# The modulation blocks of the projection stage: asked for by GpSimd's queue instead of SyncE's

## The chip, the cores and the metric

The kernel runs on one core of one Trainium2 chip. The metric is the device time of one launch in microseconds (us). Engines: PE is TensorE (the matmuls), ACT is ScalarE, DVE is VectorE, POOL is GpSimd, SP is SyncE, which here does nothing but wait on semaphores and issue DMAs. Each engine works through its own list of instructions strictly in order; they meet only through semaphores. A DMA is issued by an engine (SP or POOL in this kernel) and moved by the core's 16 DMA engines.

## The reference, cut to what matters

One inference step of a two-layer model, for 128 context tokens and 512 latent tokens of width 1024, in float32. What is computed in each layer:

```python
mod = silu(c) @ w_mod[layer] + b_mod[layer]            # 1024 -> 6 * 1024, for c_ctx and for c
sh1, sc1, g1, sh2, sc2, g2 = split(mod, 6)
h    = rms_norm(x, norm1_w) * (1 + sc1) + sh1
proj = h @ w_in                                        # 1024 -> 2304: q k v, rq rk rv, two gates, fx
mixed = concat(attention(q, k, v), retention(rq, rk, rv, gates), fourier(fx)) @ w_out
x = x + g1 * mixed
h2 = rms_norm(x, norm2_w) * (1 + sc2) + sh2
x = x + g2 * conv_ffn(h2, w_up, conv_w, conv_b, w_down)
```

and at the end a final RMSNorm of x. q and k are RMS-normed per head (hence the powers below). The part that matters here is the first line: of the 1024 x 6144 matrix `w_mod[layer]`, the last four 1024-wide column groups (g1, sh2, sc2, g2) are multiplied during the projection stage, in the shadow of `h @ w_in`.

## The kernel before, in words

All matmuls run on PE in float32 split into a leading and a trailing part, so each weight tile is staged (`w_stage`), split by ACT into `w_hi` (L1396) and by DVE into `w_lo` (L1826), and multiplied three times. Weights are cut in "units" of 256 columns, 48 a layer. SP issues a unit as two halves of two 256 KB DMAs (`weights`, L455); a half waits until the split of the same half of the unit before is done (semaphore `w_split`), because `w_stage` has one place for each half.

The projection stage of layer L is the loop over units 0 to 7 in PE's list and the "gate" part behind it. Unit u has two jobs, t = 0 and 1; write j = 2u + t. Into these jobs PE takes the **modulation blocks**: 32 blocks a layer, n = 0 to 31, each 128 x 1024 of `w_mod` (512 KB; rows of 4 KB for each partition). They go through `m_stage`, which has two places, block n into place n % 2. `mod_tiles(L, n)` on PE waits for block n's landing (`m_landed`), does 8 small matmuls on it (L562, silu_c is the stationary side, 128 x 256 the moving one), adds 1 to `m_used`, and does the same for block n + 1. It stands behind job j = 1 to 12 with blocks 2(j-1) and 2(j-1)+1, behind j = 14 and 15 with blocks 24 to 27, and twice in the gate part with blocks 28 to 31. Block n may be asked for when block n - 2 has been used: `mod_tile(L, n)` (L469) waits for `m_used` to reach 32L + n + 1, the semaphore having started at 2.

In SP's list the blocks stand between the weights: blocks 0 and 1 after unit 1 and after the first normalised activations exist (`h_ok`); then the cached keys, values and states; then for u = 0 to 7 the weights of unit u + 2 followed by blocks 4u + 2 to 4u + 5. After u = 2 stands the copy of x to memory (`x_keep`, L506, 2.5 MB). So SP waits for `m_used` with weights and the x copy queued behind it, and the other way round.

POOL's list in the projection stage has only the powers (x to -0.5, L2603) for the norms of q0, q1, q2, q3 and k (one behind each of the jobs j = 2 to 6), and then for the retention outputs r0 to r3. Each waits for DVE (`v_ok`) and is waited for by PE (`rs_ok`). Later POOL adds up softmax tiles, computes the powers n2a, n2b and, at the end of the layer, n1a and n1b. In layer 0 it also issues 16 DMAs of 512 KB for the next layer's first modulation columns (`m_next`, L2614).

Of the kernel before, what the change touches and what calls it, by code (L numbers as in the profile page):

```python
# [21 lines left out]
D = 1024  # L22
KD = D // P
# [34 lines left out]
H0 = 64  # L58
# [3 lines left out]
MT = KD * MOD_ROUNDS  # L62
V_SH1, V_SC1, V_G1, V_SH2, V_SC2, V_G2 = range(6)
# [37 lines left out]
def program(nc, x_prompt, x_sample, c, cache_k, cache_v, state_ret, c_ctx, w_mod, b_mod, norm1_w, w_in,  # L101
# [9 lines left out]
    with ExitStack() as ctx:  # L111
# [178 lines left out]
        first_sums = sem("first_sums")  # L290
# [145 lines left out]
        @block.sync  # L436
        def _(sp):
            sp.dma_start(const[:, 0:CONST_A], const_d[:, 0:CONST_A]).then_inc(loads, 16)
            sp.dma_start(rows[:, 0, :], x_prompt[0]).then_inc(row_in, 16)
            sp.dma_start(rows[:, 1:NT, :], x_sample[0].rearrange("(t p) n -> p t n", p=P)).then_inc(row_in, 16)  # L440

            def first_weights(b):

                if b >= 2:
                    sp.wait_ge(first_sums, b - 1)
                for i, v in enumerate((V_SC1, V_SH1)):
                    at = D * v + 256 * b
                    sp.dma_start(m_first[:, b % 2, i, :, :], w_mod_v[0, :, :, at:at + 256]).then_inc(first_in[b], 16)  # L448

            def weights(L, u, srcs):  # L450

                for h in range(2):
                    sp.wait_ge(w_split, JOBS * L + 2 * u + h + 1)
                    for dst, src in srcs(h):
                        ins = sp.dma_start(dst, src)  # L455
                        ins.then_inc(w_landed[h], 16)

            def stage(h, at, k, cols=256):
                return w_stage[:, h, cols * at:cols * (at + k)].rearrange("p (k n) -> p k n", k=k)

            def square_unit(w, L, col, k=8):
                def srcs(h):
                    n = min(4, k - 4 * h) // 2
                    return [(stage(h, n * b, n), w(L, slice(4 * h + n * b, 4 * h + n * b + n), col)) for b in range(2)]
                return srcs

            def mod_tile(L, n):

                sp.wait_ge(m_used, MT * L + n + 1)  # L469
                col = D * (V_G1 + n // KD)  # L470
                sp.dma_start(m_stage[:, n % 2, :], w_mod_v[L, :, n % KD, col:col + D]).then_inc(m_landed[n % 2], 16)

            def unit_in(L, u):
                if u != U_DFT:
                    weights(L, u, square_unit(lambda l, ks, c0: w_in_v[l, :, ks, c0:c0 + 256], L, IN_COLS[u]))
                else:
                    weights(L, u, lambda h: [(w_stage[:, h, 512 * b:512 * b + 512],
                                              dft_d[:, 1024 * h + 512 * b:1024 * h + 512 * b + 512]) for b in range(2)])

            first_weights(0)  # L480
            unit_in(0, 0)
            for b in range(1, 4):
                first_weights(b)

            for L in range(DEPTH):
                unit_in(L, 1)
                if L < 1:
                    sp.dma_start(const[:, CONST_A:NCONST], const_d[:, CONST_A:NCONST]).then_inc(const_in, 16)

                sp.wait_ge(first_sums, 4)  # L490
                sp.wait_ge(h_ok, KD * L + H0 + 1)
                mod_tile(L, 0)
                mod_tile(L, 1)

                sp.wait_ge(h_ok, KD * L + H0 + KD)
                sp.dma_start(k_past[:, :, :], cache_k[0, L].rearrange("(t p) g d -> p t (g d)", p=P)).then_inc(kv_in, 16)
                sp.dma_start(v_all[:, 10:14, :], cache_v[0, L].rearrange("(t p) g d -> p t (g d)", p=P)).then_inc(kv_in, 16)
                for e in range(2):
                    sp.dma_start(ret_s0[HD * e:HD * e + HD, :, :, :].rearrange("p r t v -> p (r t) v"),
                                 state_ret[0, L].rearrange("r (t e) d v -> e d (r t) v", e=2)[e]).then_inc(s0_in, 16)  # L500
                for u in range(8):
                    unit_in(L, u + 2)
                    for n in range(4 * u + 2, min(4 * u + 6, MT)):
                        mod_tile(L, n)
                    if u == 2:
                        sp.dma_start(x_keep, x[:, :, :]).then_inc(x_saved, 16)  # L506
                for n in range(4):
                    weights(L, U_OUT + n, square_unit(lambda l, ks, c0: w_out_v[l, :, ks, c0:c0 + 256], L, 256 * n))
                    if n == 0:

                        sp.wait_ge(o_ps, 4 * L + 4)
                        sp.wait_ge(x_saved, 16 * L + 16)
                        sp.dma_start(x[:, 0:4, :], x_keep[:, 0:4, :]).then_inc(x_back, 16)
                    if n == 1:

                        sp.wait_ge(tot_done, 4 * L + 4)
                        sp.dma_start(x[:, 4:8, :], x_keep[:, 4:8, :]).then_inc(x_back2, 16)
                first = 0
                for n, up, down in zip(CHUNKS, U_UP, U_DOWN):
                    with sp.Fori(0, n // 2) as i:  # L520
                        for s in range(2):
                            col = 256 * i + P * (first + s)
                            for h in range(2):
                                sp.wait_ge(w_split, JOBS * L + 4 * i + 2 * (up + s) + h + 1)

                                v = w_up_v.rearrange("l p k (g n) -> l p k g n", g=2)
                                sp.dma_start(w_stage[:, h, :].rearrange("p (k g n) -> p k g n", k=4, g=2)[:, :, 0, :],
                                             v[L, :, 4 * h:4 * h + 4, 0, bass.ds(col, P)]).then_inc(w_landed[h], 16)
                                sp.dma_start(w_stage[:, h, :].rearrange("p (k g n) -> p k g n", k=4, g=2)[:, :, 1, :],
                                             v[L, :, 4 * h:4 * h + 4, 1, bass.ds(col, P)]).then_inc(w_landed[h], 16)  # L530
                    with sp.Fori(0, 2) as i:
                        for s in range(2):
                            weights(L, down + 2 * i + s,
                                    square_unit(lambda l, ks, c0: w_down_v[l, :, slice(ks.start + first, ks.stop + first), bass.ds(c0, 256)],
                                                L, 512 * i + 256 * s, k=n))
                    first += n
                if L < 1:
                    unit_in(1, 0)

            sp.wait_ge(sq_used, KD + NSQ * DEPTH)  # L540
            sp.dma_start(new_k[0].rearrange("l p g d -> p l (g d)"), k_out[:, :, :]).then_inc(stored, 16)
            sp.dma_start(new_v[0].rearrange("l p g d -> p l (g d)"), v_out[:, :, :]).then_inc(stored, 16)
            for e in range(2):
                sp.dma_start(new_s[0].rearrange("l r (t e) d v -> e d (l r t) v", e=2)[e],
                             s_out[HD * e:HD * e + HD].rearrange("p l r t v -> p (l r t) v")).then_inc(stored, 16)

            sp.wait_ge(y_first_out, 4)
            sp.dma_start(y_prompt[0], rows[:, 0, :]).then_inc(stored, 16)
            sp.dma_start(y_sample[0, 0:P, :], rows[:, 1, :]).then_inc(stored, 16)
            for n in range(KD // 2):  # L550
                cols = slice(256 * n, 256 * n + 256)
                sp.wait_ge(y_even_out, n + 1)
                sp.wait_ge(y_odd_out, n + 1)
                sp.dma_start(y_sample[0, P:LAT].rearrange("(t p) n -> p t n", p=P)[:, :, cols], rows[:, 2:NT, cols]).then_inc(stored, 16)
            sp.wait_ge(stored, 16 * (4 + 2 + KD // 2))
# [2003 lines left out]
        def _(pool):  # L2559
# [14 lines left out]
                pool.dma_start(conv_rows[:, l, 3, :], conv_b[l].rearrange("(r n) -> r n", n=P)).then_inc(loads_late, 16)  # L2574
            pool.wait_ge(v_first, 1)
            pool.tensor_tensor(rstd[:, 0:NT], vsum[:, 0:NT], half[:, 0:NT], ALU.pow).then_inc(first_rs, 1)
            for L in range(DEPTH):
                for name, n in RS_USE.items():
                    if name == "r3":

                        pool.wait_ge(o_ps, 4 * L + 4)
                        pool.wait_ge(kp_ok, L + 1)
                        pool.sem_inc(kx_turn, 1)
                        pool.tensor_copy(kx[0:HD, :, :], kp[0:HD, :, :]).then_inc(kx_ok, 1)
# [111 lines left out]
```

## Time and profile before

| | |
|---|---|
| three timed runs | 1744.11, 1745.47 and 1751.04 us (median 1745.47) |
| profiled execution, its span (first to last instruction) | 1748.9 us; no separate time is recorded for it |
| mean granted TensorE clock | 0.990 of full |
| busy: PE, DVE, ACT, POOL | 96%, 55%, 34%, 9% of the span |
| modulation blocks in `m_stage` | 64 DMAs of 512 KB on SP's queue, median 4.6 us from issue to landing |
| blocks in `m_next` | 16 DMAs of 512 KB on POOL's queue, median 5.4 us |
| projection stage | layer 0 about 57 to 226 us, layer 1 about 911 to 1072 us |

How to read it: the times in rows are microseconds from the start of the span. A row of a timeline merges equal instructions that follow one another; the brackets give the idle time of that engine just before and what ended it. SPq is SP's DMA issuing. "Granted clock" is the share of full clock that TensorE was given in a stretch (0.5 is 1.2 GHz, 1 is 2.4 GHz). PE is the engine that is nearly always busy, so a change can pay only by a PE gap that it closes or a slow PE stretch that it removes, and can cost only by a PE gap that it opens.

### The profile page before, as it was taken

How to read it: one execution, taken by the hardware profiler on the slowest of the kernel's cores; microseconds unless marked ns; L12 is line 12 of the kernel's file. 1: busy time of each engine (PE TensorE's matmuls, PEld its weight loads, DVE VectorE, ACT ScalarE, POOL GpSimd, SP SyncE). 2: the span in 40 equal slices, each digit the busy share in tenths (PEclk: the TensorE clock that was granted, in tenths of full speed). 3: DMA queues.
4: the chain of work that ended last, by engine and by line, in shares of the span. 5: the costliest groups of instructions: out<-in, count | busy, mean ns of one | idle time of the engine just before them, and what ended most of it. 6: DMA issues, size and time to landing. Idle time of an engine off the chain costs nothing.

```text
span 1748.9 us, 30714 instructions
## 1 busy us (share of the span) xinstructions
PE 1679.6 (96%) x11901; PEld 1530.4 (88%) x11901; DVE 961.2 (55%) x1444; ACT 591.4 (34%) x1062; POOL 163.1 (9%) x140
## 2 busy tenths in 40 slices
PE   6998999999999999999999899999999999999998
PEld 4787786399999999999997788747999999999997
DVE  4234546856754664366563255687576456535554
ACT  4413236525422331233252132553443133213322
POOL 2010005700000000000001000362000000000000
PEclk9899999999999999999999999999999999999999
DMA  9553511033233224122234543102222322322222
GB/s 322 183 174 110 189 48 55 1 103 95 80 116 121 72 78 139 49 73 84 84 102 150 183 143 121 55 1 69 60 71 62 94 62 73 96 72 70 74 73 73
DMA packets 174340, 169.58 MB, mean 97 GB/s; under 512 B 10382, under 2 KB 160996, under 8 KB 173344
## 3 DMA queue, kind: packets, MB, share of 16 engines
q1 hardware_dynamic: 171456, 159.55, 29.1%
q0 software_dynamic: 2784, 8.65, 1.4%
q8 instruction: 68, 1.11, 0.3%
q14 instruction: 32, 0.26, 0.0%
HBM read 159.78 MB, written 8.39 MB: 96 GB/s over the span
## 4 chain that ended last, share of the span: by engine, by line
PE 83%; DVE 8%; ACT 3%; issue 2%; DMA 2%; SPq 1%; DVEq 0%; ACTq 0%; POOLq 0%; POOL 0%
PE psum L562 82%; DMA m_stage<-in_w_mod_dram 1%; DVE mx L2124 1%; DMA m_first<-in_w_mod_dram 1%; SPq L455 1%; ACT w_hi L1396 1%; ACT hf L1699 1%; DVE r_bc L2141 1%; DVE w_lo L1826 0%; DVE nbx L2136 0%; DVE cv L2438 0%; DVE cv L2436 0%; SPq L448 0%; DVE act_lo L2110 0%; DVE o_raw L2148 0%
## 5 line engine op out<-in xcount | busy, mean ns | idle before, releaser
L562 PE MATMUL psum<-act_hi,w_hi 128*128 128x320 f32 x2048 | 499.1, 314 | 8.6 <-DVE act_lo L2159 4.2
L562 PE MATMUL psum<-act_hi,w_lo 128*128 128x320 f32 x2048 | 491.9, 310 | 0.0
L562 PE MATMUL psum<-act_lo,w_hi 128*128 128x320 f32 x2048 | 491.7, 310 | 0.0
L562 PEld LDWEIGHTS psum<-act_hi,w_hi 128*128 128x128 f32 x2048 | 348.7, 189 | 19.9 <-issue 12.0
L562 PEld LDWEIGHTS psum<-act_lo,w_hi 128*128 128x128 f32 x2048 | 350.4, 189 | 0.0
L562 PEld LDWEIGHTS psum<-act_hi,w_lo 128*128 128x128 f32 x2048 | 349.9, 189 | 0.0
L1396 ACT ACTIVATE w_hi<-w_stage 128x1024 fp32r<-128x1024 f32 x186 | 187.4, 1047 | 191.5 <-PE psum L562 131.6
L1826 DVE TENSOR_TENSOR w_lo<-w_stage,w_hi 128x1024 fp32r<-128x1024 f32 x192 | 227.4, 1222 | 33.2 <-ACT w_hi L1396 26.8
L562 PE MATMUL psum<-g_hi,w_hi 128*128 128x320 f32 x704 | 172.5, 311 | 5.3 <-DVE g_lo L2444 5.3
L562 PE MATMUL psum<-g_hi,w_lo 128*128 128x320 f32 x704 | 171.3, 310 | 0.0
L562 PE MATMUL psum<-g_lo,w_hi 128*128 128x320 f32 x704 | 171.2, 310 | 0.0
L2434 DVE TENSOR_SCALAR cv<-u_sb,conv_l 128x641 f32<-128x641 f32 x88 | 53.9, 613 | 162.7 <-ACTq L1751 162.4
L2603 POOL TENSOR_TENSOR rstd<-vsum,half 128x10 f32<-128x10 f32 (+1 forms) x18 | 26.4, 1468 | 1159.9 <-DVEq L1820 1159.9
L562 PEld LDWEIGHTS psum<-g_hi,w_hi 128*128 128x128 f32 x704 | 120.7, 189 | 7.4 <-DVE g_lo L2444 6.6
L562 PEld LDWEIGHTS psum<-g_lo,w_hi 128*128 128x128 f32 x704 | 121.1, 189 | 0.0
L562 PEld LDWEIGHTS psum<-g_hi,w_lo 128*128 128x128 f32 x704 | 120.9, 189 | 0.0
L1747 ACT ACTIVATE u_sb<-psum 128x128 f32<-128x128 f32 x84 | 22.6, 269 | 251.1 <-PE psum L562 250.3
L2296 DVE SCALAR_TENSOR_TENSOR x<-psum,mod,x 128x128 f32 (+2 forms) x96 | 36.3, 433 | 107.2 <-PE psum L562 107.0
L2438 DVE SCALAR_TENSOR_TENSOR cv<-u_sb,conv_l,cv 128x641 f32<-128x641 f32 x88 | 78.1, 887 | 12.3 <-DVE cv L2436 8.3
L2436 DVE SCALAR_TENSOR_TENSOR cv<-u_sb,conv_l,cv 128x641 f32<-128x641 f32 x88 | 78.1, 887 | 12.2 <-DVE cv L2434 6.2
L2595 POOL TENSOR_TENSOR x<-x,pt 128x512 f32<-128x512 f32 x60 | 78.8, 1340 | 18.0 <-ACT pt L1602 18.0
L1757 ACT ACTIVATE g_hi<-gf 128x640 f32 (+1 forms) x44 | 32.5, 739 | 136.1 <-DVE gf L2442 136.1
(277 smaller groups left out, 1960.2 us busy)
## 6 DMA issues: line engine op xcount, KB each, us to landing
w_stage<-in_w_up_dram SPq DMA_DIRECT2D x176, 256.0 KB, 3.8
m_stage<-in_w_mod_dram SPq DMA_DIRECT2D x64, 512.0 KB, 4.6
w_stage<-in_w_down_dram SPq DMA_DIRECT2D x80, 256.0 KB, 3.2
w_stage<-in_w_in_dram SPq DMA_DIRECT2D x72, 256.0 KB, 5.6
m_first<-in_w_mod_dram SPq DMA_DIRECT2D x8, 1024.0 KB, 11.3
w_stage<-in_w_out_dram SPq DMA_DIRECT2D x32, 256.0 KB, 3.8
m_next<-in_w_mod_dram POOLq DMA_DIRECT2D x16, 512.0 KB, 5.4
x_keep<-x SPq DMA_DIRECT2D x2, 2560.0 KB, 12.0
```

What stands on the lines that cost most here:

```text
L455: ins = sp.dma_start(dst, src)
L562: return pe.matmul(out, lhs, rhs, start=start, stop=stop, skip_group_check=True)
L1396: act.activation(w_hi[:, u % 2, 1024 * h:1024 * h + 1024], w_stage[:, h, :], ACT.Copy).then_inc(w_hi_ok, 1)
L1747: act.activation(u_sb[:, t, 1:1 + CTX], psum[:, a, 0:CTX], ACT.Copy)
L1757: act.activation(g_hi[:, 2 * i + s, :], gf[:, :], ACT.Copy).then_inc(g_hi_ok, 1)
L1826: dve.tensor_tensor(w_lo[:, u % 2, cols], w_stage[:, h, :], w_hi[:, u % 2, cols].bitcast(F32), ALU.subtract).then_inc(w_split, 1)
L2296: ins = dve.scalar_tensor_tensor(x[:, m, lo:hi], src, mod[:, gains + m, g:g + 1], x[:, m, lo:hi], ALU.mult, ALU.add)
L2434: chain.link(dve.tensor_scalar(cv[:, t, c1], u_sb[:, t, c1], conv_l[:, 1, bass.ds(tile, 1)], conv_l[:, 3, bass.ds(tile, 1)], ALU.mult, ALU ...
L2436: chain.link(dve.scalar_tensor_tensor(cv[:, t, c1], u_sb[:, t, 0:1 + TOK], conv_l[:, 0, bass.ds(tile, 1)], cv[:, t, c1], ALU.mult, ALU.add))
L2438: tell(dve.scalar_tensor_tensor(cv[:, t, c1], u_sb[:, t, 2:3 + TOK], conv_l[:, 2, bass.ds(tile, 1)], cv[:, t, c1], ALU.mult, ALU.add), cv_ok)
L2595: pool.tensor_tensor(total, pt[:, e, 0, :] if t == 1 else total, pt[:, e, t % 3, :], ALU.add).then_inc(p_added, 1)
L2603: pool.tensor_tensor(dst, vsum[:, at:at + w], half[:, at:at + w], ALU.pow).then_inc(rs_ok, 1)
```

## The change

The function `mod_tile` moves from SP's list to POOL's, and with it all 64 block DMAs. On SP the waits for `m_used` and the block DMAs are gone; weights, caches and the copy of x keep their order. On POOL, blocks 0 and 1 are asked for at the head of each layer's list, behind `first_sums` and `h_ok` (in layer 1 that is after the power n1b of layer 0); blocks 2 and 3 before the power q0, 4 and 5 before q1, 6 and 7 before q2, 8 and 9 before q3, 10 and 11 before k, and blocks 12 to 31 all before r0.

```diff
--- before.py
+++ after.py
@@ -464,12 +464,6 @@
                     return [(stage(h, n * b, n), w(L, slice(4 * h + n * b, 4 * h + n * b + n), col)) for b in range(2)]
                 return srcs
 
-            def mod_tile(L, n):
-
-                sp.wait_ge(m_used, MT * L + n + 1)
-                col = D * (V_G1 + n // KD)
-                sp.dma_start(m_stage[:, n % 2, :], w_mod_v[L, :, n % KD, col:col + D]).then_inc(m_landed[n % 2], 16)
-
             def unit_in(L, u):
                 if u != U_DFT:
                     weights(L, u, square_unit(lambda l, ks, c0: w_in_v[l, :, ks, c0:c0 + 256], L, IN_COLS[u]))
@@ -486,11 +480,6 @@
                 unit_in(L, 1)
                 if L < 1:
                     sp.dma_start(const[:, CONST_A:NCONST], const_d[:, CONST_A:NCONST]).then_inc(const_in, 16)
-
-                sp.wait_ge(first_sums, 4)
-                sp.wait_ge(h_ok, KD * L + H0 + 1)
-                mod_tile(L, 0)
-                mod_tile(L, 1)
 
                 sp.wait_ge(h_ok, KD * L + H0 + KD)
                 sp.dma_start(k_past[:, :, :], cache_k[0, L].rearrange("(t p) g d -> p t (g d)", p=P)).then_inc(kv_in, 16)
@@ -500,8 +489,6 @@
                                  state_ret[0, L].rearrange("r (t e) d v -> e d (r t) v", e=2)[e]).then_inc(s0_in, 16)
                 for u in range(8):
                     unit_in(L, u + 2)
-                    for n in range(4 * u + 2, min(4 * u + 6, MT)):
-                        mod_tile(L, n)
                     if u == 2:
                         sp.dma_start(x_keep, x[:, :, :]).then_inc(x_saved, 16)
                 for n in range(4):
@@ -2574,8 +2561,21 @@
                 pool.dma_start(conv_rows[:, l, 3, :], conv_b[l].rearrange("(r n) -> r n", n=P)).then_inc(loads_late, 16)
             pool.wait_ge(v_first, 1)
             pool.tensor_tensor(rstd[:, 0:NT], vsum[:, 0:NT], half[:, 0:NT], ALU.pow).then_inc(first_rs, 1)
+
+            def mod_tile(L, n):
+
+                pool.wait_ge(m_used, MT * L + n + 1)
+                col = D * (V_G1 + n // KD)
+                pool.dma_start(m_stage[:, n % 2, :], w_mod_v[L, :, n % KD, col:col + D]).then_inc(m_landed[n % 2], 16)
+
             for L in range(DEPTH):
+                pool.wait_ge(first_sums, 4)
+                pool.wait_ge(h_ok, KD * L + H0 + 1)
+                mod_tile(L, 0)
+                mod_tile(L, 1)
                 for name, n in RS_USE.items():
+                    for tile in {"q0": (2, 3), "q1": (4, 5), "q2": (6, 7), "q3": (8, 9), "k": (10, 11), "r0": range(12, MT)}.get(name, ()):
+                        mod_tile(L, tile)
                     if name == "r3":
 
                         pool.wait_ge(o_ps, 4 * L + 4)
```

## Rows read from the trace of the kernel before

**Rows 1.** The page: span.

```profile
span 1748.9 us, 30714 instructions
```

**Rows 2.** Chain of waits, layer 0: start us, us, what held the chain.

```profile
61.39 7.23 DMA m_stage<-in_w_mod_dram
```

**Rows 3.** Timeline of PE: products on modulation blocks; start us, us, [idle before <-releaser].

```profile
67.35 1.08 PE L562 MATMUL psum<-m_stage,silu_c 128*32 128x256 f32 x8 [2.57 <-DMA m_stage<-in_w_mod_dram]
...
68.67 1.08 PE L562 MATMUL psum<-m_stage,silu_c 128*32 128x256 f32 x8 [0.23 <-DMA m_stage<-in_w_mod_dram]
...
176.52 0.64 PE L562 MATMUL psum<-m_stage,silu_c 128*32 128x256 f32 x8 [0.37 <-DMA m_stage<-in_w_mod_dram]
...
177.78 0.64 PE L562 MATMUL psum<-m_stage,silu_c 128*32 128x256 f32 x8 [0.62 <-DMA m_stage<-in_w_mod_dram]
...
209.86 1.07 PE L562 MATMUL psum<-m_stage,silu_c 128*32 128x256 f32 x16
...
910.07 1.07 PE L562 MATMUL psum<-m_stage,silu_c 128*32 128x256 f32 x16
...
919.35 0.64 PE L562 MATMUL psum<-m_stage,silu_c 128*32 128x256 f32 x8 [0.75 <-DMA m_stage<-in_w_mod_dram]
...
920.57 0.64 PE L562 MATMUL psum<-m_stage,silu_c 128*32 128x256 f32 x8 [0.59 <-DMA m_stage<-in_w_mod_dram]
...
929.50 1.07 PE L562 MATMUL psum<-m_stage,silu_c 128*32 128x256 f32 x16
```

**Rows 4.** Busy by stretch: PE, PEld, DVE, ACT, POOL; granted clock, DMA share, GB/s.

```profile
67.30:69.80 2.50, 2.22 (x17) 0.53 (x17) 0.40 (x1) 0.00 (x0) 0.00 (x0) 0.50 0.20 41
69.80:81.50 11.70, 11.70 (x59) 11.51 (x60) 0.17 (x1) 0.71 (x1) 1.96 (x1) 0.68 0.54 175
...
921.20:929.50 8.30, 8.30 (x60) 8.11 (x58) 0.17 (x1) 0.70 (x1) 1.96 (x1) 1.00 0.75 248
```

**Rows 5.** Timeline of SP's DMA issues; for a merged row, the first start.

```profile
56.88 3.96 SPq L455 DMA_DIRECT2D w_stage<-in_w_in_dram  x4
60.88 9.26 SPq L471 DMA_DIRECT2D m_stage<-in_w_mod_dram  x4
...
118.64 0.43 SPq L506 DMA_DIRECT2D x_keep<-x  x1
...
172.73 0.80 SPq L471 DMA_DIRECT2D m_stage<-in_w_mod_dram  x2
...
204.81 0.82 SPq L471 DMA_DIRECT2D m_stage<-in_w_mod_dram  x2
```

**Rows 6.** Timeline of GpSimd (POOL).

```profile
242.62 1.96 POOL L2603 TENSOR_TENSOR rstd<-vsum,half 128x10 f32<-128x10 f32 x1 [120.94 <-DVEq L1820]
...
897.13 0.85 POOL L2603 TENSOR_TENSOR rstd<-vsum,half 128x3 f32<-128x3 f32 x1 [16.20 <-DVEq L1820]
922.76 1.96 POOL L2603 TENSOR_TENSOR q_rs<-vsum,half 128x10 f32<-128x10 f32 x1 [24.78 <-DVEq L1820]
```

**Rows 7.** Modulation blocks, SP's queue, issues at 60-62 and 172-174 us.

```profile
DMA to landing us min/median/max: 6.4/6.8/7.2
...
DMA to landing us min/median/max: 3.8/4.2/4.6
```

**Rows 8.** Next-layer blocks, GpSimd's queue: all sixteen, then the four issued at 501-503 us.

```profile
L2614 POOL DMA_DIRECT2D m_next<-in_w_mod_dram x16: 537/540/639, 430.3 to 663.3; - x16
...
DMA to landing us min/median/max: 4.2/5.4/6.6
```

**Rows 9.** Waits, 40 to 260 us: us in total, times, longest.

```profile
ACT w_hi L1396 <- DMA w_stage<-in_dft_dram: 14.7, 1, 14.7
```

**Rows 10.** Timeline of VectorE: splits of two halves of a unit.

```profile
87.79 2.36 DVE L1826 TENSOR_TENSOR w_lo<-w_stage,w_hi 128x1024 fp32r<-128x1024 f32 x2
...
204.28 2.36 DVE L1826 TENSOR_TENSOR w_lo<-w_stage,w_hi 128x1024 fp32r<-128x1024 f32 x2
```

**Rows 11.** The page, DMA issues: KB each, median us to landing.

```profile
x_keep<-x SPq DMA_DIRECT2D x2, 2560.0 KB, 12.0
```

## The prediction

> **What bounds the kernel now.** The page comes first: the span is 1748.9 us [rows 1], and PE is busy for 96% of it, so only PE gaps and slow PE stretches are to be won. The page gives no time of the profiled execution beside its span; the sum below is made against 1748.9 and its difference is carried to the median of the timed runs, 1745.47, which is 3.4 us lower. Next the chain of waits over the projection stage of layer 0: among long PE pieces it has one long DMA piece, a modulation block asked for at 61.39 and waited for 7.23 us [rows 2]. Third, PE's timeline at the products on these blocks, because only there does the change act on PE: the brackets show waits of 2.57 and 0.23 us (blocks 2 and 3) and 0.37 and 0.62 us (blocks 20 and 21) in layer 0, and 0.75 and 0.59 us (blocks 2 and 3) in layer 1 [rows 3]; layer 1's blocks 20 and 21 repeat layer 0's. Every other pair follows on the work before it without an idle bracket. Fourth, the stretches with their granted clock: after the 2.57 us wait PE ran at 0.50 until 69.8 and at 0.68 on average until 81.5, while the same job in layer 1 had 1.00 and took 8.30 us in place of 11.70 [rows 4]. So the block wait of layer 0 is followed by half clock (1.2 GHz), the shorter waits of layer 1 are not. Last the two queues: SP asks for blocks 2 and 3 only at 60.88, behind four weight DMAs that began at 56.88 [rows 5].
>
> **What goes away.** Blocks 2 and 3 of layer 0 may be asked for when blocks 0 and 1 have been used, some 57.1 and 57.5 us (SP was then at its cached keys and weights). POOL waits there for nothing else, so it asks 3.5 us earlier. PE wants block 2 at 67.35 - 2.57 = 64.8, 7.6 us after that. The slowest landing in the crowded stretch on SP's queue took 7.2 us [rows 7], so both waits should go: in layer 0, 2.57 + 0.23 = 2.8. Layer 1: blocks 0 and 1 end their products at 910.07 + 1.07 = 911.1, PE wants block 2 at 918.6, again 7.5 us later; 0.75 + 0.59 = 1.3 goes, and 0.2 more since two products that follow each other at once take 1.07 and not twice 0.64 [rows 3]: 1.5.
>
> The clock: with the products and the job behind them at full clock, layer 0 needs 1.07 + 8.30 = 9.4 us from the moment PE wants block 2 to the end of that job, as against 81.5 - 64.8 = 16.7 now. That is 7.3 in all: 2.8 waiting and 4.5 half clock. I take the full 7.3, since layer 1 kept its clock through 1.3 us of waiting in the same place; the lower end is 2.8.
>
> **What is added.** POOL spends 0.54 us on issuing a block [rows 8], SP about 0.4 (two in 0.80) [rows 5]. From issue, SP's quiet pair lands after 3.8 and 4.6 us [rows 7]; POOL's four land after 4.2 at the least, 5.4 in the median and 6.6 at the most, each behind the one before [rows 8], so about 4.2 and 5.0 for the first two. Counted from the issue of the first, a pair is there after 3.8 and 5.0 on SP, after 4.2 and 5.5 on POOL. That matters where a pair has no spare:
> - Blocks 20, 21. Issued at 172.73 [rows 5] and already late. The second decides: 0.45 later, in two layers 0.9. From below it could be 0 or a gain, as SP's DFT weights no longer come right behind; from above 1.0 each.
> - Blocks 4, 5. New: they stand behind the power q0. Layer 1: power from 922.76 for 1.96 us [rows 6], so asked at 924.75, there at 928.95 and 930.25; wanted at 929.50 and half a microsecond later, 930.0 [rows 3]. 0.25, and the same in layer 0 once its clock is full: 0.5. Ends 0 and 2.
> - Blocks 26, 27. Asked at 204.81 [rows 5], there at 209.0 and 210.3, wanted at 209.86 and 210.4 [rows 3]: just in time when alone. But SP is now free to ask for unit 9's weights as soon as unit 8 is split, from 204.28 + 1.2 = 205.5 [rows 10], which is no longer held back by blocks 26 to 29. A pair behind 1 MB of weights waited 2.8 (blocks 2 and 3 above). I take 0.7 a layer, nearer to the quiet row because the pair is asked for first: 1.4. Ends 0 and 5.6 for both layers.
>
> Costed at nothing: POOL's own time, 64 x 0.54 = 35 us, lies in its idle stretches; no power comes later, since blocks 12 to 31 are asked for by 217.5 and r0's power starts at 242.62 [rows 6], and for q0 to k the blocks to be waited for have been used before DVE has the sums ready. If that cover were gone, PE would wait for the power. Blocks 0 and 1 of layer 1 come behind n1b's power, at 898.0, and are wanted at 910.07 [rows 3, 6]: 12 us against 5.5. SP's weights come earlier, and ACT's waits for them, 14.7 us for the DFT table [rows 9], shrink; but no PE gap of 0.3 us or more in the stage is a wait for a split, so that gains nothing. The copy of x moves from 118.64 [rows 5] to behind unit 4's weights, after the split that starts at 87.79 [rows 10], and takes 12.0 us [rows 11], so to about 102; blocks 8 and 9 are asked for in that time with some 7.5 us of room. 0 taken, 2.8 a layer at most.
>
> Sum: - 7.3 - 1.5 + 0.9 + 0.5 + 1.4 = - 6.0. The profiled span would be 1742.9, the median 1745.5 - 6.0 = **1739.5 us**.
>
> The Trainium skill speaks against the change in "SBUF — State Buffer", section "SBUF: two separate sides": a DMA of GpSimd's queue has its descriptors written by GpSimd, which certain VectorE operations lock out of a shared port, so the transfer waits; it advises SyncE's or ScalarE's queue. The next section's figures are some 620 ns alone and 3100 ns beside such an operation; at 2.5 us for six pairs the sum would be 9 us on the slower side. This case's sixteen DMAs of that queue, issued beside VectorE's work, took 537 to 639 ns to issue [rows 8], which bears no sign of it.
>
> **The rivals.**
> - A. The waits of blocks 2 and 3 go, but the half clock after them stays in layer 0, because the many small products and the start-up before them also count. For it: 0.50 begins with the products, which barely load PE. Against: layer 1. Price: - 2.8 - 1.5 + 0.9 + 0.25 + 1.4 = - 1.8, so 1743.7.
> - B. Nothing is won at blocks 2 and 3, since the same 2 MB (four weight DMAs, two blocks) must pass the same 16 DMA engines between 57 and 68 us whichever queue asks. Then - 6.0 falls to + 2.8 (the costs alone): 1748.3. Against it: the blocks' 1 MB would be served beside the weights, not after them. The skill's "DMA: Bandwidth & Descriptors", section "Issuing engines are not separate DMA queues", says as much: several issuers save only issuing time. By that rule alone the sum would be B's.
> - C, the slower side. SP's weights, no longer held back, meet the blocks that have no spare, in the last third of the stage: at blocks 26 and 27 PE waits as long as at 2 and 3 now, 2.8, and half clock follows, 4.5. 7.3 a layer in place of 0.7 adds 13.2: 1752.7. It decides once the waits opened, with their slow stretches, exceed the 8.8 us that are won; at a second such pair (28 and 29) the time would be 1767. Against: weights leave SP 0.7 us behind the pair, not 4 us ahead.
> - D. GpSimd's descriptors are delayed by VectorE, as the skill's first rule has it. In rows: by half a w_lo split, the longest VectorE operation there (2.36 for two, 1.2 each) [rows 10], at the three pairs without spare in two layers: 6 x 1.2 = 7.2 in the worst case: 1746.7.
>
> **Chances.** Forecast 0.47, A 0.24, B 0.12, C 0.10 (of it 0.04 with a second pair), D 0.07. The forecast's own range is 1735 to 1743: its unknown costs at their low ends give 2.8 less, 1736.7, and a half-clock stretch or two of the kernel may come or go. The range of all, 1735 to 1750, leaves out C and the best of the forecast. About 0.5%, or 8.7 us, is what a measurement can tell from no change. Faster by that is below 1736.8: 0.12, the lower part of the forecast. Slower is above 1754.2: 0.05, C with more than one pair. The rest, 0.83, is within 0.5%.
>
> **What would show it.** In the profile after: blocks 2 and 3 issued by POOL at about 57.2, no idle bracket on their products in either layer, and granted clock 1.00 until the products of blocks 4 and 5, about 7 us earlier than now (A: bracket gone, clock 0.5; B: bracket of 2 us or more). Brackets of about 0.8 and 0.6 at blocks 20 and 21, some tenths at 5 and 27; more than 2 us at 26 to 29 is C. Weight DMAs of unit 9 at 205.5 less the shift. Issues above 0.7 us on POOL, or landings above 6 us away from SP's traffic, are D. A power on POOL that starts later against the job that feeds it would prove the order on POOL misread, and with it the sum.

## The result, and the profile after

The changed kernel took 1755.37 us in the median of nine runs (1752.57 to 1759.39), the kernel before 1750.82 in nine runs of the same group (1744.11 to 1755.06; the three runs that the prediction started from are among them). The ratio on record is 1.0045 (95% interval 1.0027 to 1.0063), so it is slower by 0.45%, some 8 us. This ratio is not the quotient of the two medians, which lie only 4.6 us apart (0.26%); all ratios below are of the same kind. A second group gave 1.0051 (1.0026 to 1.0075). The forecast was 6.0 us faster. The amount is inside what the prediction called no change, but the direction is wrong, since both intervals lie wholly above 1. Of the 15.9 us between the forecast 1739.5 and the measured 1755.37, 5.4 are the kernel before itself, whose median rose from 1745.47 to 1750.82 with the six further runs.

The page of the changed kernel: span; busy time of each engine; the blocks with their median landing.

```profile
span 1752.1 us, 30714 instructions
...
PE 1677.9 (96%) x11901; PEld 1528.7 (87%) x11901; DVE 959.7 (55%) x1444; ACT 589.6 (34%) x1062; POOL 199.4 (11%) x204
...
m_stage<-in_w_mod_dram POOLq DMA_DIRECT2D x64, 512.0 KB, 4.7
```

The span is 3.2 us above [rows 1]; this one execution took 1753.87 us, among the quicker of the nine. The blocks have moved to GpSimd's queue and land after 4.7 us in the median, as good as the 4.6 before. What the change did is therefore not visible in the averages. PE's timeline shows it, at the products on the blocks (start us, us, idle before in brackets):

```profile
63.94 1.25 PE L549 MATMUL psum<-m_stage,silu_c 128*32 128x256 f32 x16
...
77.26 1.08 PE L549 MATMUL psum<-m_stage,silu_c 128*32 128x256 f32 x8 [3.72 <-DMA m_stage<-in_w_mod_dram]
78.55 1.08 PE L549 MATMUL psum<-m_stage,silu_c 128*32 128x256 f32 x8 [0.21 <-DMA m_stage<-in_w_mod_dram]
...
176.10 0.64 PE L549 MATMUL psum<-m_stage,silu_c 128*32 128x256 f32 x8 [1.62 <-DMA m_stage<-in_w_mod_dram]
177.34 0.64 PE L549 MATMUL psum<-m_stage,silu_c 128*32 128x256 f32 x8 [0.60 <-DMA m_stage<-in_w_mod_dram]
...
212.08 0.64 PE L549 MATMUL psum<-m_stage,silu_c 128*32 128x256 f32 x8 [0.72 <-DMA m_stage<-in_w_mod_dram]
...
928.35 0.64 PE L549 MATMUL psum<-m_stage,silu_c 128*32 128x256 f32 x8 [1.49 <-DMA m_stage<-in_w_mod_dram]
929.61 0.64 PE L549 MATMUL psum<-m_stage,silu_c 128*32 128x256 f32 x8 [0.62 <-DMA m_stage<-in_w_mod_dram]
...
1026.80 0.64 PE L549 MATMUL psum<-m_stage,silu_c 128*32 128x256 f32 x8 [1.65 <-DMA m_stage<-in_w_mod_dram]
1028.07 1.01 PE L549 MATMUL psum<-m_stage,silu_c 128*32 128x256 f32 x8 [0.63 <-DMA m_stage<-in_w_mod_dram]
```

Read against [rows 3]: the waits at blocks 2 and 3 are gone (the row at 63.94), as forecast. Two new ones stand at blocks 4 and 5, 3.72 and 0.21 us in layer 0, 1.49 and 0.62 in layer 1. Blocks 20 and 21 wait 1.62 and 0.60 (before: 0.37 and 0.62), and layer 1 repeats it. Block 27 waits 0.72, and 0.82 in layer 1. All block waits of the two layers added up: 6.1 us before, 12.1 after.

The granted clock (PE, PEld, DVE, ACT, POOL busy; then clock, DMA share, GB/s), first five rows of the changed kernel, then one of the kernel before:

```profile
57.00:66.00 9.00, 9.00 (x72) 7.95 (x71) 0.01 (x1) 1.97 (x3) 0.73 (x2) 1.00 0.75 238
77.00:86.00 9.00, 8.02 (x35) 5.24 (x36) 1.55 (x3) 2.71 (x3) 3.07 (x3) 0.50 0.09 17
178.00:182.00 4.00, 4.00 (x22) 4.00 (x23) 3.01 (x3) 0.00 (x0) 0.53 (x1) 0.57 0.78 250
930.00:943.00 13.00, 12.49 (x88) 10.74 (x80) 4.61 (x6) 3.50 (x4) 3.07 (x3) 0.87 0.61 205
1028.00:1032.00 4.00, 3.93 (x24) 3.15 (x25) 1.59 (x2) 0.00 (x0) 0.83 (x2) 0.57 0.57 171
...
178.00:182.00 4.00, 4.00 (x39) 3.65 (x32) 0.82 (x1) 0.99 (x1) 0.00 (x0) 1.00 0.96 338
```

Full clock now lasts to block 4, where it did not before [rows 4], but the half clock (1.2 GHz) has only moved: it lasts 10.2 us, from 75.9 (within the 3.72 us wait) to 86.1, as it lasted 10.2 us from 67.0 before. New are stretches of 3.4 us behind the waits at blocks 20 and 21 of either layer and one of 3.4 us from 932.6, behind blocks 4 and 5 of layer 1 (0.57 and 0.87 are means of rows that are partly half clock). Not every stretch has a block wait ahead of it: the kernel before has one of 3.4 us from 135.3, the changed kernel one from 1000.9, and at neither does PE wait for a block.

What this adds up to can be read from the length of the two stages, from the first products on blocks (56.47 and 910.07 before, 55.71 and 908.98 after) to the end of the last, here the kernel before and then the changed one:

```profile
224.75 1.07 PE L562 MATMUL psum<-m_stage,silu_c 128*32 128x256 f32 x16
1071.35 1.07 PE L562 MATMUL psum<-m_stage,silu_c 128*32 128x256 f32 x16
...
226.46 1.07 PE L549 MATMUL psum<-m_stage,silu_c 128*32 128x256 f32 x16
1077.32 1.07 PE L549 MATMUL psum<-m_stage,silu_c 128*32 128x256 f32 x16
```

Both stages together took 331.7 us before and 341.2 after, 9.5 us more. The waits account for 6.0. Half clock in the stages went from 13.7 us to 23.9; such a stretch costs about half its length (the job of 8.30 us took 11.70 at a mean clock of 0.68 [rows 4]), so some 5 us more, part of it inside the waits. Outside the two stages this one profile is 6.3 us shorter than the one before, which is why the spans differ by 3.2 only; two stretches of half clock fewer there (10 us in all in place of 17) are some 3.4 of it, and the rest was not traced.

Why blocks 4 and 5 are so late is in the chain of waits of layer 0 (start us, us, what held the chain; SP's weights, ACT's split, VectorE's sums, POOL's power, POOL's issue, and, behind a landing of 7.18 us, PE):

```profile
58.77 7.44 DMA w_stage<-in_w_in_dram
...
66.23 1.07 ACT w_hi L1383
...
68.47 0.17 DVE vsum L1927
...
68.77 1.99 POOL q_rs L2603
70.76 0.56 POOL m_stage L2569
...
78.55 3.32 PE psum L549 x18
```

It is a ring through five engines. Unit 2's weights land late, because the blocks 2 and 3 now share the DMA engines with them (their second half was being split at 65.4 before, their first at 62.3; now 66.2 and 64.9). ACT and VectorE split the weights first and form q0's sums after that; in the kernel before, the split was done in time and the sums (72.01) waited 4.31 us for PE. So q0's power starts at 68.77, 3.6 us after block 3's products in place of 2.6. (The 2.6 was measured while PE ran at half clock; in layer 1, at full clock, it is 2.6 in place of 1.6.) This distance is what counts, because at full clock PE wants block 4 some 8.3 us after block 3's products, and blocks 4 and 5 stand behind the power:

```profile
56.68 1.05 POOL L2569 DMA_DIRECT2D m_stage<-in_w_mod_dram  x2 [8.58 <-PE psum L549]
...
70.72 1.12 POOL L2569 DMA_DIRECT2D m_stage<-in_w_mod_dram  x2
...
171.32 1.76 POOL L2569 DMA_DIRECT2D m_stage<-in_w_mod_dram  x2 [14.05 <-PE psum L549]
```

They leave at 70.72 although their places have been free since 64.6 and 65.2. Then they meet unit 3's weights, which SP may now ask for as soon as unit 2 is split (67.24 to 69.45), so that they take long:

```profile
DMA to landing us min/median/max: 6.5/6.8/7.2
```

### The profile page after: what moved, and what is told of

Its sections match the earlier page's. It is cut to its first block, busy times and chain, and to the rows that moved or that the text cites. A ratio compares the mean times of both kernels' runs of the same rounds, so it can differ in the third digit from the quotient of the medians.

```text
span 1752.1 us, 30714 instructions
## 1 busy us (share of the span) xinstructions
PE 1677.9 (96%) x11901; PEld 1528.7 (87%) x11901; DVE 959.7 (55%) x1444; ACT 589.6 (34%) x1062; POOL 199.4 (11%) x204
## 4 chain that ended last, share of the span: by engine, by line
PE 81%; DVE 8%; DMA 3%; ACT 3%; issue 3%; SPq 1%; POOL 1%; DVEq 0%; ACTq 0%; POOLq 0%
PE psum L549 80%; DMA m_stage<-in_w_mod_dram 2%; DVE mx L2111 1%; DMA w_stage<-in_w_in_dram 1%; ACT w_hi L1383 1%; DMA m_first<-in_w_mod_dram 1%; ACT hf L1686 1%; SPq L455 1%; DVE r_bc L2128 1%; DVE w_lo L1813 0%; DVE cv L2425 0%; DVE cv L2423 0%; SPq L448 0%; DVE nbx L2123 0%; DVE o_raw L2135 0%
## 5 line engine op out<-in xcount | busy, mean ns | idle before, releaser
L2423 DVE SCALAR_TENSOR_TENSOR cv<-u_sb,conv_l,cv 128x641 f32<-128x641 f32 x88 | 78.1, 888 | 12.1 <-DVE cv L2421 6.2
```

The costliest lines, as they stand in the source:

```text
L2423: chain.link(dve.scalar_tensor_tensor(cv[:, t, c1], u_sb[:, t, 0:1 + TOK], conv_l[:, 0, bass.ds(tile, 1)], cv[:, t, c1], ALU.mult, ALU.add))
```

## The experiments

Ratios are to the kernel before on the same chip, with 95% intervals. Two theories for the loss stood at the start. ORDER: a block behind a power on POOL's in-order list leaves too late. TRAFFIC: SP's weights, no longer held back, compete with blocks that have no spare. A third, LOCK, is about block 20 alone: certain VectorE copies hold up POOL's issuing of a DMA.

**e1_early: blocks one power earlier.** (Blocks 4 and 5 before q0's power, 6 and 7 before q1's, and so on.)

```diff
-for tile in {"q0": (2, 3), "q1": (4, 5), "q2": (6, 7), "q3": (8, 9), "k": (10, 11), "r0": range(12, MT)}...
+for tile in {"q0": (2, 3, 4, 5), "q1": (6, 7), "q2": (8, 9), "q3": (10, 11), "k": (12, 13), "r0": range(14, MT)}...
```

> Blocks 4 to 13 are asked for one power earlier (4 and 5 before q0's power, and so on); all else as in the changed kernel, whose ratio to the kernel before is 1.0045. Theory ORDER (the loss comes from blocks 4 and 5 standing behind q0's power): POOL asks for blocks 4 and 5 within 1 us of the use of 2 and 3 (4.5 us after now in layer 1, 6.1 in layer 0), the waits of 3.72 and 0.21 us (layer 0) and 1.49 and 0.62 (layer 1) go, with layer 0's half clock behind them; 6 us from the waits and up to 4 from the clock: ratio 0.998 to 1.001. Theory TRAFFIC (the weights that SP now asks for early hold the blocks up): the blocks still meet unit 3's weights, land after 6.5 us and more, but they now have 12 us in layer 0 and 9 in layer 1, so little would be left here either; the waits at 20 and 21 (2.2 us a layer) and at 27 (0.8) stay under both. Theory QUEUE (POOL's queue is slow in itself): ratio stays above 1.003.

Measured: 1.0006 (0.9993 to 1.0020). Products on blocks 4 and 5, both layers:

```profile
73.65 1.07 PE L549 MATMUL psum<-m_stage,silu_c 128*32 128x256 f32 x16
...
923.29 1.07 PE L549 MATMUL psum<-m_stage,silu_c 128*32 128x256 f32 x16
```

No bracket is left at blocks 2 to 5, and no half clock stands between 57 and 90 us in layer 0. The edit gives back 0.4%, nearly all of the loss, as ORDER said; TRAFFIC too expected little to be left here, so this run alone does not part the two. It does not bring the kernel measurably below the one before: the waits at blocks 20, 21 and 27 remain (6.8 us with layer 1's), with stretches of half clock behind 20 and 21, and about cancel what blocks 2 and 3 won. Block 9 of layer 0 waits 0.51, which was not expected.

**e2_hold: SP keeps its waits, the blocks stay on POOL.**

```diff
                     unit_in(L, u + 2)
+                    for n in range(4 * u + 2, min(4 * u + 6, MT)):
+                        hold(L, n)        # sp.wait_ge(m_used, MT * L + n + 1)
```

> The block DMAs stay on POOL as in the changed kernel, but SP keeps its waits for the use of the blocks at the old places, so weights and the x copy leave when they did before. TRAFFIC: blocks 4 and 5 land after about 4.5 and 5 us in place of 6.5 and 7.2, the waits at 4 and 5 fall by 2 us in layer 0 and 1.3 in layer 1, the one at block 27 (0.8) goes; ratio about 1.001. ORDER: the asking for 4 and 5 stays behind q0's power, the wait in layer 0 stays at 1.5 us or more; ratio 1.002 to 1.004. The wait at block 20 (1.62) does not move under either.

Measured: 1.0124 (1.0099 to 1.0149), far worse than either theory said. At blocks 4 and 5 of layer 0 the wait did fall, to 0.34 and 0.59, further than ORDER allowed; in layer 1 it stayed (1.73 and 0.66). The fall cannot be put down to the edit: the unaltered changed kernel, profiled again, waited 0.64 there (after_again below). But see SP and PE at blocks 20 and 21:

```profile
174.47 1.76 SPq L455 DMA_DIRECT2D w_stage<-in_dft_dram  x4
```

```profile
180.54 0.64 PE L554 MATMUL psum<-m_stage,silu_c 128*32 128x256 f32 x8 [3.19 <-DMA m_stage<-in_w_mod_dram]
183.76 1.08 PE L554 MATMUL psum<-m_stage,silu_c 128*32 128x256 f32 x8 [2.59 <-DMA m_stage<-in_w_mod_dram]
```

SP's wait for the use of the same blocks ends at the same moment as POOL's, so the DFT weights begin to leave while POOL is still issuing block 20 (from 174.19) and before it comes to block 21 (175.4); the two landed after 6.3 and 8.3 us. Blocks 12 and 13 met the x copy: it left at 117.15, the two only at 120.53, behind the power of k, and they landed after 8.8 and 9.9 us (waits 1.08 and 1.03 us). All block waits: 19.6 us. In the kernel before, the same releases happened, but with the block first in the same queue, and the pair landed after 3.8 and 4.6 us [rows 7] though the DFT weights (from 173.58) came right behind it. So the old waits on SP were no burden: the queue's order kept the urgent transfer ahead. TRAFFIC is real, but its worst case is not an early weight, it is a weight released together with the block from another queue.

**e3_first_pair: only blocks 2 and 3 on POOL, all else as before.**

```diff
-                        mod_tile(L, n)                      # SP, in its old place
+                        if n not in (2, 3):
+                            mod_tile(L, n)
...
+                    for tile in {"q0": (2, 3)}.get(name, ()):   # POOL, own semaphores m_soft
+                        mod_tile(L, tile)
```

> The kernel before, with blocks 2 and 3 of each layer alone asked for by POOL (own semaphores for them), all others by SP as before. The half of the prediction that forecast a gain, alone: the waits 2.57 + 0.23 and 0.75 + 0.59 us go and layer 0 keeps full clock: 8.8 us less at most, ratio 0.995; 4.3 us less if the half clock stays or moves to the next gap, ratio 0.9975. If the early blocks only push unit 2's weights back, and with them q0's sums and power, nothing is late behind that, since blocks 4 and 5 stay on SP. Rival (the same bytes pass the same DMA engines anyway): ratio 1.000.

Measured: 0.9966 (0.9950 to 0.9981), and 0.9966 (0.9955 to 0.9977) in the run e3_again. Products of blocks 2 to 5 in layer 0 and the stretch behind:

```profile
67.80 1.07 PE L565 MATMUL psum<-m_stage,silu_c 128*32 128x256 f32 x16
77.15 1.07 PE L565 MATMUL psum<-m_stage,silu_c 128*32 128x256 f32 x16
...
66.00:80.00 14.00, 13.48 (x114) 11.80 (x112) 2.70 (x4) 4.72 (x6) 2.21 (x2) 1.00 0.70 227
```

No waits, full clock. Some 6 us faster: the forecast's gain exists, at two thirds of the 8.8 us (the first interval is 3.3 to 8.7 us, so the 8.8 lie at its edge). Rival B's 1.000 is excluded. The block waits that remain in both layers are 2.3 us, all at 20 and 21.

**e4_two_source: VectorE's copies of the keys in another form.**

```diff
-dve.tensor_copy(kp[0:HD, g, :], k2[0:HD, :])
-chain.link(dve.tensor_copy(k2_hi[:, :], k2[:, :]))
+dve.tensor_tensor(kp[0:HD, g, :], k2[0:HD, :], k2[0:HD, :], ALU.max)
+chain.link(dve.tensor_tensor(k2_hi[:, :], k2[:, :], k2[:, :], ALU.max))
```

> The changed kernel, with VectorE's two copies of the keys (SBUF to SBUF, 0.55 us each) written as the maximum of a tensor with itself, so with two sources; same values. In the changed kernel POOL's issue of block 20 takes 1.24 us in both layers, where 62 others take 0.53 to 0.62, and ends just as the second of these copies ends. Theory LOCK (a one-source copy keeps GpSimd from writing descriptors): the issue of block 20 falls to 0.53 and the wait at block 20 from 1.62 to about 0.9 us. Rival (the issue is slow for another reason, such as the state of the queue): it stays at 1.24. The copies themselves get longer, 0.8 to 1 us each; the time changes by less than 2 us either way.

In the changed kernel the issue of the pair took 1.76 us (the row at 171.32 above), 1.24 of it for block 20, in place of 0.53. VectorE at that time:

```profile
171.41 0.55 DVE L2026 CAST kp<-k 64x768 fp32r<-64x768 f32 x1
171.89 0.55 DVE L2027 CAST k_hi<-k 128x768 fp32r<-128x768 f32 x1
172.47 0.95 DVE L2028 TENSOR_TENSOR kp<-k,k_hi 64x768 fp32r<-64x768 f32 x1
```

The issue ends at 172.56, just behind the second copy. With the two-source form (POOL's issue, then PE's products):

```profile
165.79 1.05 POOL L2569 DMA_DIRECT2D m_stage<-in_w_mod_dram  x2 [14.04 <-PE psum L549]
...
170.09 0.64 PE L549 MATMUL psum<-m_stage,silu_c 128*32 128x256 f32 x8 [1.14 <-DMA m_stage<-in_w_mod_dram]
171.32 0.64 PE L549 MATMUL psum<-m_stage,silu_c 128*32 128x256 f32 x8 [0.59 <-DMA m_stage<-in_w_mod_dram]
```

1.05 us for the pair, 0.53 each, in both layers, and the wait at block 20 fell from 1.62 and 1.65 to 1.14 and 1.04. The time did not fall measurably: 1.0066 (1.0040 to 1.0092, four runs), an interval that overlaps the changed kernel's.

The run met LOCK's number, but it is a weaker test than it was meant to be, because the longer copies also moved VectorE's work against POOL's. VectorE at that time in e4_two_source:

```profile
166.11 0.42 DVE L2024 COPY k<-kT 64x512 f32<-64x512 f32 x1
...
166.69 0.95 DVE L2026 TENSOR_TENSOR kp<-k 64x768 fp32r<-64x768 f32 x1
```

The rewritten copies start at 166.69, when POOL's issue of the pair (165.79 to 166.84) is nearly over; block 20's issue does not lie beside them at all. What speaks for LOCK is elsewhere. In all seven profiles that have block 20 on POOL and the copies unaltered, in both layers, its issue took 1.10 to 1.24 us and ended 0.12 us after the end of the second copy, though it began anywhere from 0.10 us before the first copy to 0.04 us after its start. And the two-source subtraction behind the copies (the row at 172.47) lies beside the whole issue of block 21, which took 0.53. So the delay by these two copies is well supported; that a two-source form of them would remove it was not shown. Nor does every one-source copy delay an issue: the 64 x 512 copy at 166.11 lies beside parts of both issues, and both took 0.53. The Trainium skill has this rule in "SBUF — State Buffer", section "SBUF: two separate sides", and the trace agrees with it at blocks 20 and 21 (0.7 us lost beside the two copies, nothing beside the two-source subtraction) but not at the 64 x 512 copy.

**e5_traffic: SP holds back unit 3's weights until block 5 is used and unit 9's until block 27 is.**

```diff
                 for u in range(8):
+                    if u in (1, 7):
+                        sp.wait_ge(m_used, MT * L + {1: 5, 7: 27}[u] + 3)
                     unit_in(L, u + 2)
```

> The changed kernel, but SP holds unit 3's weights back until block 5 has been used, and unit 9's until block 27 has. TRAFFIC (early weights slow the blocks' landing): blocks 4 and 5 land after 4.0 to 4.6 us as in a quiet queue in place of 6.5 and 7.2 (layer 0) and 5.3 and 6.0 (layer 1); PE's wait there falls from 3.9 to about 1.5 us in layer 0 and from 2.1 to 0.6 in layer 1; block 27's 0.72 and 0.83 fall to 0. Some 5 us less waiting than the changed kernel, ratio about 1.001 to 1.002. ORDER alone (the place behind q0's power): the landings don't change, ratio stays at 1.0045.

Measured: 1.0030 (1.0018 to 1.0042) against 1.0051 (1.0026 to 1.0075) for the changed kernel in the same group. The intervals overlap, so for the time this is only a hint, and 1.0030 lies above the 1.001 to 1.002 expected. The profile says more, here at blocks 4 and 5 of layer 0:

```profile
77.74 0.64 PE L551 MATMUL psum<-m_stage,silu_c 128*32 128x256 f32 x8 [0.61 <-DMA m_stage<-in_w_mod_dram]
79.04 0.64 PE L551 MATMUL psum<-m_stage,silu_c 128*32 128x256 f32 x8 [0.65 <-DMA m_stage<-in_w_mod_dram]
...
DMA to landing us min/median/max: 3.9/4.3/4.6
```

They land after 3.9 and 4.6 us, not 6.5 and 7.2, and wait 1.3 us, not 3.9; block 27 waits no more in either layer. Layer 0 alone would prove little: in after_again and in e4_two_source, where nothing is held back, the pair of layer 0 also landed after 4.1 and 4.8 us; unit 3's weights left from 64.9 on there, and from 67.24 on in the changed kernel's first profile. Layer 1 is the firm case: landings of 5.3 and 6.0, 5.9 and 6.6, 6.2 and 6.9 us and waits of 2.1, 2.6 and 2.8 us in the three profiles without the hold, 4.0 and 4.6 us and a wait of 0.6 us with it. What stays at 4 and 5 is the place behind the power.

**e6_p20: only blocks 20 and 21 on POOL.** The edit is that of e3_first_pair with (20, 21) in place of (2, 3), asked for before r0's power.

> The kernel before, with blocks 20 and 21 of each layer alone asked for by POOL, before r0's power. It prices POOL's queue where a pair has no spare, without the power order. LOCK and latency: issue 1.24 us for block 20, waits of 1.6 and 0.6 us a layer in place of 0.35 and 0.64, so 2.5 us in all: ratio 1.0014, the half clock unchanged. If the queue costs nothing in itself: 1.000.

Measured: 1.0027 (1.0010 to 1.0043), about 4.7 us where 2.5 were expected; the interval, 1.7 to 7.5 us, holds both. Layer 1, products and the stretch behind them:

```profile
1024.33 0.64 PE L565 MATMUL psum<-m_stage,silu_c 128*32 128x256 f32 x8 [1.63 <-DMA m_stage<-in_w_mod_dram]
1025.56 0.86 PE L565 MATMUL psum<-m_stage,silu_c 128*32 128x256 f32 x8 [0.59 <-DMA m_stage<-in_w_mod_dram]
...
1026.00:1030.00 4.00, 4.00 (x24) 3.65 (x21) 2.25 (x3) 0.00 (x0) 0.00 (x0) 0.59 0.84 249
```

The waits are as expected, 1.63 and 0.59. What was not in the expectation is the clock behind them: 3.4 us of half clock in both layers, which the kernel before does not have there. Such a stretch costs half of itself, some 1.7 us; with waits 1.3 us longer a layer that makes about 2 x (1.3 + 1.7) = 6.0, against the 4.7 measured. That this half clock follows the waits is what the profiles agree on. With blocks 20 and 21 on POOL it stands behind them in 14 of 16 layers (eight profiles), where the pair waited 1.7 us or more; with the two on SP, in none of 8 (four profiles), where it waited 1.0 to 1.4. It was not tried by itself.

**e7_rest: blocks 0 to 3 back on SP, 4 to 31 on POOL.**

```diff
-                        mod_tile(L, n)                      # SP, in its old place
+                        if n < 4:
+                            mod_tile(L, n)
...
+for tile in {"q1": (4, 5), "q2": (6, 7), "q3": (8, 9), "k": (10, 11), "r0": range(12, MT)}...   # POOL
```

> The changed kernel with blocks 0 to 3 back on SP, asked for as before (behind unit 2's weights); blocks 4 to 31 stay on POOL, 4 and 5 behind q0's power. The costs without the gain: if costs and gain simply add, 1.0045 + 0.0034 = 1.008. CHAIN (in layer 0 of the changed kernel the early blocks 2 and 3 delay unit 2's weights, these VectorE's split, that q0's sums and power, and so blocks 4 and 5): q0's power starts 2.6 us after block 3's products in place of 3.6 and the wait at block 4 in layer 0 is about 1 us shorter than 3.72, so 1.006 to 1.007. The half clock of layer 0 is back under both.

Measured: 1.0035 (1.0016 to 1.0053), so no worse than the whole change and a little better if anything. The parts do not add. Layer 0, blocks 2 to 5:

```profile
66.84 0.67 PE L565 MATMUL psum<-m_stage,silu_c 128*32 128x256 f32 x8 [2.19 <-DMA m_stage<-in_w_mod_dram]
68.09 1.08 PE L565 MATMUL psum<-m_stage,silu_c 128*32 128x256 f32 x8 [0.59 <-DMA m_stage<-in_w_mod_dram]
79.77 1.07 PE L565 MATMUL psum<-m_stage,silu_c 128*32 128x256 f32 x16
```

The old waits at 2 and 3 are back and the pair 4 and 5 waits for nothing: q0's power starts 2.6 us after block 3's products here and the pair lands after 3.9 and 4.6 us. In layer 0 part of this is the half clock itself (6.8 us from 67.3): it makes PE want block 4 only 10.6 us after block 3's products, in place of 8.3. Layer 1, at full clock, is the clean case:

```profile
928.85 1.18 PE L565 MATMUL psum<-m_stage,silu_c 128*32 128x256 f32 x16
```

The power starts 1.6 us after block 3's products there, as in the kernel before, the pair lands after 4.1 and 4.7 us and costs 0.1 us at most (1.18 in place of 1.07), where the changed kernel waited 2.1. That is what the prediction had reckoned with. So CHAIN, the ring shown above, holds. Inside the whole change, asking for blocks 2 and 3 early wins nothing that can be measured; it moves the wait to 4 and 5.

**after_again and e9_mid.** after_again is the changed kernel unaltered. e9_mid has blocks 2 to 13 on POOL in e1_early's order and 14 to 31 on SP:

```diff
-                        mod_tile(L, n)                      # SP, in its old place
+                        if n not in tuple(range(2, 14)):
+                            mod_tile(L, n)
...
+for tile in {"q0": (2, 3, 4, 5), "q1": (6, 7), "q2": (8, 9), "q3": (10, 11), "k": (12, 13)}...   # POOL
```

> The changed kernel once more, unaltered, on the chip of this group, so that the group has its own reference. Both theories: ratio 1.003 to 1.006 to the kernel before.

> Only blocks 2 to 13 of each layer go by POOL, each asked for as soon as the block two before it is used (4 and 5 before q0's power, and so on, as in e1_early); blocks 14 to 31 stay on SP. It joins the parts that the earlier runs priced: the gain at blocks 2 and 3 (ratio 0.9966 alone), no pair behind a power, no pair without spare on POOL's queue. ORDER and LOCK together (the queue costs nothing where a pair has spare): waits at 2 to 5 nil, 20 and 21 as before (1.0 us a layer), no wait at 27, the two 3.4 us stretches of half clock behind blocks 20 and 21 gone: ratio 0.996 to 0.998. QUEUE (each of the 24 blocks costs something by itself): above 0.999. TRAFFIC: SP's weights and x copy leave early here too, so up to 0.5 us of wait at block 9 and not more.

> The kernel before with blocks 2 and 3 alone on POOL, once more, on the chip of this group, as e9_mid's reference: ratio 0.995 to 0.998, no wait at 2 to 5, no half clock in the projection stage. If e9_mid is not worse than this, the ten further blocks on POOL cost nothing; if it is, by more than 0.1%, the early weights or the queue do.

Measured: after_again 1.0051, e9_mid 0.9955 (0.9939 to 0.9971), e3_again 0.9966 (0.9955 to 0.9977). In after_again the waits at blocks 4 and 5 of layer 0 were 0.64 us only and layer 1's 2.58, so this term changes from execution to execution. The power stood 2.3 us behind block 3's products in layer 0 and 2.4 in layer 1. e9_mid and e3_again cannot be told apart, and both are faster than the kernel before, by 6 to 8 us: ten more blocks a layer on POOL cost nothing measurable where they do not stand behind a power and have spare. Two expectations were missed. e9_mid has waits at blocks 8 and 9 (0.86 us, where up to 0.5 was allowed), with 6.8 us of half clock from 102.5 on behind them, and at 29 (0.57), all in layer 0. And e3_again, expected without half clock in the projection stages, has 3.4 us of it from 127.0 and from 990.6; no block is waited for there.

## Why the prediction was wrong, point by point

- **Blocks 2 and 3: right.** Both waits went in both layers, the clock stayed full over 57 to 66 us, so rival A (the half clock stays) is out. One reading was loose: from 60.88 back to 57.1 it is 3.8 us and not 3.5, which no term uses. Rival B, that the same bytes pass the same engines anyway, is refuted by e3_first_pair; what it had right is that someone pays, here unit 2's weights.
- **Blocks 4 and 5: the step that failed.** Priced at 0.25 us a layer, with 2 for both as the upper end; measured 3.9 and 2.1, with half clock behind them in both layers (10.2 and 3.4 us). Profiled again, the unaltered kernel showed 0.6 and 2.6, so layer 0's size changes from one execution to the next, and layer 1's is steadier. The place behind q0's power was seen. Two inputs were read from the kernel before that the change itself moves: the start of the power (the prediction kept layer 1's 1.6 us behind block 3's products for both layers; it was 3.6 and 2.6) and the landing (6.5 and 7.2 us in layer 0, 5.3 and 6.0 in layer 1, where 4.2 and 5.0 were taken from a quiet queue). SP's freed weights were looked at for blocks 26 and 27 only, and they meet 4 and 5 as well. e1_early removes the wait by taking the pair out from behind the power, e5_traffic removes the second input, e7_rest restores the first.
- **"No power comes later": wrong for q0.** In layer 1 too it starts 2.6 us after block 3's products in place of 1.6. The claim looked at what blocks a power on POOL, not at what delays its sums on VectorE.
- **Blocks 20 and 21: sized too low, and a ground dismissed wrongly.** 0.45 a layer forecast, 1.3 measured (2.2 less 1.0), beyond the upper end of 1.0. In e4_two_source, where the issue took 0.53, 0.5 to 0.6 us of it went. The prediction quoted the rule and set it aside because sixteen DMAs of POOL's queue showed no sign of it [rows 8]. Those lay in other stages, and long issues stand only where block 20 meets the two copies. Rival D had the mechanism, but at six places and by w_lo: in the changed kernel nine issues lie beside a w_lo split, and each took 0.53 us. And the half clock that such waits bring was charged in rival C alone; in e6_p20 it stands here too.
- **Blocks 26 and 27: right, in size and cause.** 0.7 a layer forecast, 0.72 and 0.82 measured, and nothing once e5_traffic holds unit 9's weights back.
- **Sum.** In waits the forecast was 4.3 won and 2.8 lost; measured 4.1 won, 10.1 lost. The 4.5 us of layer 0's clock were won at one place and lost at the next, and three stretches of 3.4 us came on top (at blocks 4 and 5 of layer 1, and at 20 and 21 of either layer). The two stages became 9.5 us longer in these profiles. Rival C named the right mechanism for the slower side (freed weights meet a tight pair, half clock follows), at the wrong pair.

## What to carry to other kernels

Before a transfer is moved to another engine's list, look at what stands ahead of it there, and recompute that work's start with the change made: here the moved blocks delayed weights, the weights a split, the split the sums, and the sums the power ahead of the next blocks. One queue also is a priority: the block ahead of the weights was protected by order alone, and two queues released by one event lose that. Move only the transfers that gain (here blocks 2 and 3: 0.34% faster, as against 0.45% slower for all), and keep those without spare on the queue where they stand first.

## What the runs showed of the hardware

A DMA issue on GpSimd's queue took 1.10 to 1.24 us in place of 0.53 beside two one-source VectorE copies from SBUF to SBUF (64 and 128 partitions, 768 elements, 0.55 us each), and ended 0.12 us after the second of them in all 14 cases; beside a two-source subtraction of 64 x 768, beside w_lo splits, and beside a one-source copy of 64 x 512 it took 0.53. 512 KB blocks in a quiet queue land after 3.8 and 4.6 us from SyncE's queue and 4.0 and 4.6 from GpSimd's; close to 1 MB of weights from the other queue, 5.3 to 8.3; behind the 2.5 MB copy of x (e2_hold), 8.8 and 9.9. Behind the waits at blocks 20 and 21 (2.2 us a layer in most) the granted clock fell to half (1.2 GHz) for 3.4 us or more in both layers of every kernel that had these blocks on GpSimd's queue, except in layer 1 of e4_two_source and of e5_traffic; at the 3.72 us wait it fell for 10.2 us. Waits of the same length need not have the same outcome: two waits for VectorE, 0.98 and 1.07 us, stand ahead of a 3.4 us stretch in the kernel before (from 135.3) and ahead of none in e3_first_pair.
